# A decoder trunk with experts: the transposes of the gated rows between the two up units

## The diff under test

The step waits for the gated rows ahead of the first up unit (which writes the bank that VectorE's product reads), and transposes them between the first and the second up unit. `turn` keeps its own wait. The steps written out outside the loops stay as they were.

```diff
                         pe.wait_ge(ex_silu, n)
                         for h in range(2):
                             ex_unit(j + h, odd, 4 * h, 0, v)
+                        pe.wait_ge(hidden_ready, n + FCH)
+                        ex_unit(j + 2, odd, 0, 1, v)
                         turn(n)
-                        for h in range(2):
-                            ex_unit(j + 2 + h, odd, 4 * h, 1, v)
+                        ex_unit(j + 3, odd, 4, 1, v)
                         pe.wait_ge(exT_lo_ready, n)
                         down(j + 4, v, False)
```

## What the kernel has to compute

```python
def swiglu(h, w_gate, w_up, w_down):
    return (jax.nn.silu(h @ w_gate) * (h @ w_up)) @ w_down

def moe_swiglu(h, w_router, w_gate, w_up, w_down):
    ...
    for e in range(N_EXPERTS):
        out = out + combine[..., e:e + 1] * swiglu(h, w_gate[e], w_up[e], w_down[e])
    return out
```

## Baseline

| | |
|---|---|
| median of 3 runs | 1749.68 us (1748.36 to 1749.78) |
| the profiled execution | 1748.23 us, span 1746.4 us |
| TensorE matmul busy | 1732.4 us, 99% |
| VectorE busy | 1356.0 us, 78% |
| ScalarE busy | 1115.2 us, 64% |
| 900 to 1000 us, within the experts | TensorE 100.00, VectorE 91.34, ScalarE 76.52 us busy, 363 GB/s |
| TensorE's granted clock | 0.997 of full speed |

### Its profile

The page is one execution under the profiler, slowest core; times in us unless marked ns, Lnnn a source line. Parts: engine busy times, 40 slices in busy tenths (PEclk is TensorE's granted clock), DMA queues, the critical chain, the costliest instruction groups (busy, mean ns, idle before and its releaser), DMA issues.

```text
span 1746.4 us, 24216 instructions
## 1 busy us (share of the span) xinstructions
PE 1732.4 (99%) x8315; PEld 1440.3 (82%) x8315; DVE 1356.0 (78%) x1410; ACT 1115.2 (64%) x1298; POOL 4.6 (0%) x11
## 2 busy tenths in 40 slices
PE   9999999999999999999999999999999999999997
PEld 6898888888888988888888888888888888888886
DVE  7765566445577755689999899999899999899987
ACT  4655445434456544477777777777777777777776
POOL 0000000000000000000000000000000000000000
PEclk9999999999999999999999999999999999999999
DMA  9544556555555455859999989999899999899990
GB/s 355 174 154 160 193 168 205 192 187 175 193 177 176 153 168 181 304 205 378 378 353 370 365 317 381 380 351 366 312 383 373 360 368 375 314 374 379 362 364 26
DMA packets 208537, 486.89 MB, mean 279 GB/s; under 512 B 8620, under 2 KB 9940, under 8 KB 208468
## 3 DMA queue, kind: packets, MB, share of 16 engines
q1 hardware_dynamic: 206852, 483.41, 77.4%
q10 hardware_dynamic: 1616, 2.62, 0.5%
HBM read 484.96 MB, written 1.05 MB: 278 GB/s over the span
## 4 chain that ended last, share of the span: by engine, by line
PE 99%; DMA 0%; DVE 0%; ACT 0%; issue 0%; SPq 0%
PE ps L594 29%; PE ps L589 28%; PE ps L590 28%; PE ps L660 3%; PE ps L643 1%; PE ps L645 1%; PE ps L652 1%; PE ps L716 1%; PE ps L712 1%; DMA raw<-in_w_in_dram 0%; PE ps L1065 0%; PE ps L1066 0%; PE ps L1170 0%; PE ps L1171 0%; PE ps L670 0%; PE ps L852 0%
## 5 line engine op out<-in xcount | busy, mean ns | idle before, releaser
L435 DVE TENSOR_TENSOR w_lo<-raw,w_hi 128x1024 fp32r<-128x1024 f32 x580 | 678.2, 1219 | 182.1 <-ACT w_hi L427 180.4
L427 ACT ACTIVATE w_hi<-raw 128x1024 fp32r<-128x1024 f32 x578 | 576.9, 1055 | 253.3 <-PE ps L594 247.1
L435 DVE TENSOR_TENSOR w_lo<-deep,w_hi 128x1024 fp32r<-128x1024 f32 x336 | 391.9, 1219 | 42.7 <-ACT w_hi L427 42.2
L427 ACT ACTIVATE w_hi<-deep 128x1024 fp32r<-128x1024 f32 x336 | 334.5, 1055 | 76.4 <-PE ps L594 76.4
L589 PE MATMUL ps<-w_hi,ex_hi 128*128 128x512 f32 x900 | 357.2, 397 | 0.0
L590 PE MATMUL ps<-w_hi,ex_lo 128*128 128x512 f32 x892 | 347.7, 390 | 0.0
L594 PE MATMUL ps<-w_lo,ex_hi 128*128 128x512 f32 x900 | 278.2, 390 | 0.0
L589 PE MATMUL ps<-w_hi,xT_hi 128*128 128x512 f32 x624 | 245.3, 393 | 0.0
L590 PE MATMUL ps<-w_hi,xT_lo 128*128 128x512 f32 x624 | 243.0, 389 | 0.0
L594 PEld LDWEIGHTS ps<-w_lo,ex_hi 128*128 128x128 f32 x900 | 168.9, 188 | 36.1
L589 PEld LDWEIGHTS ps<-w_hi,ex_hi 128*128 128x128 f32 x900 | 169.1, 188 | 34.7 <-issue 0.2
(11 more groups left out here) (284 smaller groups left out, 1509.1 us busy)
## 6 DMA issues: line engine op xcount, KB each, us to landing
deep<-in_moe_w_gate_dram SPq DMA_DIRECT2D x64, 1024.0 KB, 7.1
raw<-in_moe_w_down_dram SPq DMA_DIRECT2D x64, 1024.0 KB, 6.6
raw<-in_w_in_dram SPq DMA_DIRECT2D x60, 1024.0 KB, 5.2
deep<-in_moe_w_up_dram SPq DMA_DIRECT2D x56, 1024.0 KB, 7.3
raw<-in_moe_w_up_dram SPq DMA_DIRECT2D x56, 1024.0 KB, 7.5
raw<-in_moe_w_gate_dram SPq DMA_DIRECT2D x48, 1024.0 KB, 7.1
deep<-in_moe_w_down_dram SPq DMA_DIRECT2D x48, 1024.0 KB, 6.0
raw<-in_dense_w_gate_dram SPq DMA_DIRECT2D x14, 1024.0 KB, 5.0
```

What stands on the lines that cost most here:

```text
L427: nc.scalar.activation(w_hi[:, j % SPLIT, HALVES[half]], unit[:, HALVES[half]], ACT.Copy)\
L435: nc.vector.tensor_tensor(w_lo[:, j % SPLIT, part], source(j)[0][:, part], w_hi[:, j % SPLIT, part].bitcast(F32), ALU.subtract).then_inc(l ...
```

## Forecast, written ahead of the run

The prediction took TensorE to bound the experts, so the move saves nothing there; waits of about 0.03 us in each of 43 changed steps add about 1.3 us, giving 1751 us, range 1748 to 1757.5 us.

## Timing with the edit

Slower: a run takes 0.81% more time than it did.

The changed kernel takes 1762.41 us (median of 4 runs, 1762.16 to 1764.05) beside 1749.02 us for the kernel before in the same comparison: a ratio of 1.0081, 95% interval 1.0069 to 1.0093. It is slower by 13.4 us, where 1751 us with a range of 1748 to 1757.5 us was forecast.

What follows compares the result with a forecast made beforehand.

Steps and rivals of the forecast that it cites:

- TensorE bounds, and a move can only add a wait: In the experts, TensorE has no gap and never waits for a split weight, so the move saves nothing on it.
- The new wait for the gated rows ahead of the first up unit: The old wait for `hidden_ready` and `ex_act`, one unit earlier; the product it waits for ends long before.
- The down unit's remainder is ready 0.04 us before its weight load is due: In an ordinary step: remainder ready about 1063.08 us, load due 1063.12; wait 0 to 0.1 us, say 0.03, in 43 steps.
- VectorE's work per period is 15.0 us of 16.8, so the lag is made up before the next turn: Per step, VectorE's twelve halves at about 1.15 us and two of 0.6 leave room to catch up before the next transposes.
- The strongest way to the other side: Remainder comes after TensorE stopped for it; restarts cost 43 x 0.2 = 8.6 us, giving 1758.3 us; slower overall had chance 0.28.

## Looking back

### Why the prediction missed

The change put the turn (the four transposes of the gated rows) one unit of weights (1 MB) later in TensorE's queue. Behind the turn stands a chain on the other engines: ScalarE copies the turned rows (`exT_hi`), applies silu and rounds the next weights (`w_hi`), and VectorE writes the low part of the turned rows (`exT_lo`) and the remainders of the weights (`w_lo`). The cause of the slower time is that TensorE waits at several places for what this chain makes, and now leaves it one unit, 2.7 us, less time. By the stages, 14.1 us of loss are: about 8.3 us at the three pair ends, where one pair of experts gives way to the next (9.7 less fifteen steps of 0.09), 3.9 us in the 43 changed steps, and most of the rest, 1.7 us, at the four changes of expert inside the pairs, where TensorE waits for `ey_lo`, the low part of the finished expert's output (2.5 us of idle weight loads in total, 0.9 before).

**TensorE bounds, and a move can only add a wait.** Right. TensorE did the same work in the same period wherever it did not wait. With the waits of the steps and of the pair ends taken away, by two reorderings on VectorE and ScalarE and with all late turns kept, the kernel took 1748.83 us, ratio 1.0002 (0.9993 to 1.0012).

**The new wait for the gated rows ahead of the first up unit is harmless.** Right: in the changed kernel the trace has one single wait for them, 0.3 us of a weight load, ahead of the very last turn and not of an up unit.

**The down unit's remainder is ready 0.04 us before its weight load is due; a wait of 0.03 us in each of 43 steps, 1.3 us.** The place of the wait was right. The due time was misread, and the cost was three times as high: the period went from 16.81 to 16.90 us, 0.09 us and 3.9 us in all. The prediction took the start of the first low products from the chain of waits (1063.34), and the lead of the load, 0.22 us, from the timeline of another unit. In the timeline of the same step these products start at 1063.18 and their load at 1062.95, so the load stood 0.39 us ahead of the chain's figure, and with one unit less it was due 3.28 us behind the turn's end. The remainder ended 3.41 us behind it, as computed (1048.90 + 1.22 - 1046.71): 0.13 us too late, and not 0.04 us early. The load started 0.05 us after that, 0.2 us late in all 43 steps. TensorE lost 0.09 us each time, less than the load was late. With silu moved behind the rounding, 0.5 us out of this chain, the wait vanished in all 43 steps.

**VectorE's work per period is 15.0 us of 16.8, so the lag is made up before the next turn.** This step failed, and it is the one that put the time outside the range. It holds inside the loops: VectorE idled 1.04 us ahead of a late turn's rows. It does not hold where the second expert's loop ends and the next pair begins. There no gate and up units of a next step follow, and the last rows are turned right behind the step's down units: the turns stood 11.36 us apart before (982.63 to 993.99) and 8.7 us after, and the second half of the gather of the next pair's rows then needs `exT_lo`. From the first of these turns to this `exT_lo` ScalarE and VectorE need 12.7 us before and 12.6 after the change. TensorE came after 13.3 us before, and after 10.5 us with the change, and waited 2.1 us, three times. With the late turn in these three steps alone the kernel lost 10.8 us (10.2 by the stages, of 14.1). With all turns late, and the turned rows taken ahead of one unit's remainder in VectorE's queue at the pair ends, it lost 6.1 us. The prediction put its margins on one ordinary step and multiplied by 43; the stages behind the loops had margins of their own (0.5 us at the pair end) that it did not look at.

**The strongest way to the other side: a restart costs 0.2 us, 43 times, 1758.3 us.** This was the wrong rival. TensorE's weight loads did idle 0.2 us each time, but the products hid more than half of it; the main loss was in the three pair ends, which no rival named.

**Nothing was said of the clock.** The wait of 1.96 us at the second pair end was followed by a granted clock of 0.57 over 4 us, most of it at 1.2 GHz, and this cost 1.5 us more than the same wait elsewhere; where only the three last turns were late, it happened behind two of three waits. The Trainium skill, TensorE: Matmul & The Clock Gate, Part 1, says that the chip sets this clock by how busy the engine has lately been. The traces agree in part: the three falls at the pair ends came behind a wait, but three equal waits brought none, and in three of six traces the clock also fell to 0.57 ahead of the experts, from 752 to 756 us, where TensorE's records show no idle time in front of it.

That a queue off the bound sets the time agrees with the Trainium skill, Perfetto Trace Analysis, Optimization Strategies: when the matmul engine idles for others, work on those that block it. Here the two reorderings on VectorE and ScalarE, with no work removed, took the ratio from 1.0081 back to 1.0002.

### What to carry to other kernels

When an operation that starts a chain on other engines moves, take the distance from it to each of its consumers, at every place where the code follows it with something else than in the steady loop: first and last steps, pair ends, peeled copies. Compare that distance with the length of the in-order queue in between, not with the mean load of the engine. Take both ends of a margin from one view and one step: here a start from the chain and a lead from a timeline were 0.16 us apart and turned a late load into an early one. A margin under 0.1 us by the records is no margin.

### What the runs showed of the hardware

A weight load that started 0.05 us behind the end of the record that it waited for, and 0.2 us behind its due time, cost 0.09 us of TensorE's time, 43 times alike. Waits of TensorE of 2.0 us were followed by a granted clock of about 0.6 over the next 4 us in three of six cases and by full clock in the other three, between kernels and within one kernel; such a fall cost about 1.5 us. A fall to 0.57 over 4 us stood also at 752 to 756 us in three of six executions, without an idle stretch of TensorE in front of it; what lies ahead of the experts took 1.3 to 1.6 us longer there.
